# Squares of the first four attention row tiles taken in the state-space program instead of at the head of the attention program

## The chip, the cores and the metric

The kernel runs on the eight cores of one Trainium2 chip. Each core works by itself on its own half of one of the four prompt sequences (2048 tokens) and on 16 of the 128 sample tokens; there is no exchange between cores. The time is the device time in microseconds (us) of the slowest core.

## The reference, cut to what matters

One layer of a hybrid decoder with D_MODEL 1024. What the change touches is the norm at the entrance of the layer, which both branches start from:

```
def rms_norm(x, g):
    xf = x.astype(jnp.float32)
    y = xf * lax.rsqrt(jnp.mean(xf * xf, axis=-1, keepdims=True) + NORM_EPS)
    return (y * g.astype(jnp.float32)).astype(x.dtype)

h = rms_norm(x, norm1_g)
proj = h @ w_in                       # q | k | v | u | gates
attn_out = attend(q, k, v, sinks)     # window of 128, 8 heads, 2 kv heads
ssm_out  = s5_branch(u, ...)          # scan, y = Re(C h) + D u, gelu, GLU
merged = (sigmoid(gates[..., :D_MODEL]) * (attn_out @ w_branch_attn)
          + sigmoid(gates[..., D_MODEL:]) * (ssm_out @ w_branch_ssm))
x = x + merged @ w_out
h2 = rms_norm(x, norm2_g)
x = x + (silu(h2 @ w_ffn_gate) * (h2 @ w_ffn_up)) @ w_ffn_down
```

A last rms_norm follows. The inner part of a norm is one sum of squares per token; this document is about who computes that sum for 512 tokens, and when.

## The kernel before, in words

The kernel is two programs that run one after the other on all engines of a core, each in a block of its own; a block ends with a barrier of all engines.

**The first program** (the state layer: `ssm_act`, `ssm_dve`, `ssm_pe`, `ssm_pool`, `ssm_sp`) takes 34 row tiles of x through the norm and the u projection, turns them, and scans them. A list written out by hand, `order`, sets the order of its steps, and each engine walks it. Its last steps are V (state inputs), Y (outputs of the state layer, four steps of four 128x512 banks, `Y` on TensorE and `y_out` with its Gelu on ScalarE), Z (turning the Gelu outputs) and G (the GLU matmuls, Sigmoid on ScalarE in `g_out`). A step Y(q) waits on TensorE for the semaphore `hp`, which VectorE raises at the end of `scan_unit(1, q)`. Once the large DMA of the Toeplitz tiles has landed (`tt_in`), GpSimd (POOL) issues, ahead of their use, the loads of the first four attention row tiles into `xs_f[0..3]` (L1213, semaphores `xa_in0` to `xa_in3`), then the weights `wqk` and six conversions of weight slots to bf16 in DRAM (`cast`, L1162).

**The second program** (`main_act`, `main_dve`, `main_pe`, `main_pool`, `main_sp`) works through four blocks of 512 tokens. The first of them is preceded by its attention alone: norm, q/k/v projection, rotation, scores, softmax, weighted sum, with nothing beside it. Then comes for each block M (gates and merge), O (output projection), F (feed-forward up) and Dn (feed-forward down); the attention of the next block is interleaved with O and F. Within the first attention:

- ScalarE takes the squares of a row tile with a row sum into one column of `st1` (`x_square`, L1806), and after four tiles one square root over the four columns (`x_root`, L1813). Before the change both run in the order: four squares, root, then the square and the root of the 16 sample rows `xsm`, loaded by POOL as the first instruction of this program (L1470).
- VectorE inverts the roots (`x_rinv`, L1544) and scales the row tiles (`x_scaled`, L1553).
- TensorE turns them (`turned`, L2008), ScalarE copies the result (`x_out`, L1822), TensorE projects (`q_proj`, L2018). TensorE's code has all five turns ahead of the first projection.

The square of a tile is written in bf16 to a scrap tile (`sqj`; in the first program `junk`), only its row sum is used. All of SBUF that is not permanent is one tile, `arena`, so most operands read "arena" in the trace. The four kept tiles `xs_f` begin at `AHEAD`, above everything that the second program lays out.

## Time and profile before

| | |
|---|---|
| three runs | 1237.18, 1239.41, 1383.8 us; median 1239.41 |
| the profiled execution, its own time | 1237.4 us |
| span of the slowest core (core 3) in it | 1235.8 us |
| spans of the eight cores | 1227.9 to 1235.8 us |
| TensorE busy | 1035.2 us, 84% |
| VectorE busy | 688.0 us, 56% |
| ScalarE busy | 524.3 us, 42% |
| GpSimd busy | 180.7 us, 15% |
| mean DMA rate | 151 GB/s |

The span runs from a core's first instruction to its last; the execution's own time has 1.6 us more around it. Busy shares are averages over very different stages: the first 280 us are the state layer, the next 90 the first attention, and the rest the four blocks, in which TensorE is nearly always busy.

### The profile page before, as it was taken

The numbers are of one execution on the slowest core, as the hardware profiler recorded it, in microseconds if no ns is written. First come the engines' busy times: TensorE is split into PE (matmuls) and PEld (weight loads), VectorE is DVE, ScalarE is ACT, GpSimd is POOL, SyncE is SP. The second block draws the span as 40 slices with busy tenths as digits, with TensorE's granted clock in tenths as the row PEclk, the third lists the DMA queues.
The fourth block names the chain that finished last, engine by engine and source line by source line (L and its number), as shares of the span: only waits on it lengthen the run. The fifth ranks groups of instructions, "written<-read, shape, count | busy, mean of one in ns | idle before, by whom it ended". The sixth has DMA issues, their size and how long they took to land.

```text
span 1235.8 us, 21464 instructions; the slowest of 8 cores (1227.9 to 1235.8 us)
## 1 busy us (share of the span) xinstructions
PE 1035.2 (84%) x6486; PEld 569.6 (46%) x6486; DVE 688.0 (56%) x1332; ACT 524.3 (42%) x1099; POOL 180.7 (15%) x175
## 2 busy tenths in 40 slices
PE   2867875485559589999999999999999989789995
PEld 1444543253224244444445444444544458368842
DVE  4998697963444345654555655455556444344433
ACT  4866772275455145440536542154644133322202
POOL 0739000101240011120100111010111001000000
PEclk9988897697759789999999999999999999889998
DMA  8446869978549998994792346484334348134422
GB/s 246 139 103 137 171 114 114 170 102 173 103 86 209 161 184 213 166 217 136 222 272 97 123 134 177 159 254 147 103 123 133 124 152 258 52 137 137 138 85 71
DMA packets 56590, 186.67 MB, mean 151 GB/s; under 512 B 12160, under 2 KB 18464, under 8 KB 55296
## 3 DMA queue, kind: packets, MB, share of 16 engines
q1 hardware_dynamic: 43008, 128.88, 35.0%
q0 software_dynamic: 13472, 56.42, 26.4%
q8 instruction: 57, 0.93, 0.3%
q14 instruction: 53, 0.43, 0.1%
HBM read 204.85 MB, written 37.03 MB: 196 GB/s over the span
## 4 chain that ended last, share of the span: by engine, by line
PE 51%; DVE 9%; ACT 6%; issue 5%; DMA 3%; POOL 2%; DVEq 1%; ACTq 0%; POOLq 0%; SPq 0%
PE ps L2174 14%; PE ps L2135 12%; PE ps L2206 10%; PE ps L2152 4%; PE vv L2018 4%; DVE arena L1597 3%; DMA arena<-wcast 3%; ACT arena L1878 2%; POOL arena L1463 2%; PE ps L2190 2%; DVE arena L1608 2%; ACT arena L1967 1%; PE vv L2037 1%; DVE arena L1553 1%; PE ps L2008 1%
## 5 line engine op out<-in xcount | busy, mean ns | idle before, releaser
L2174 PE MATMUL ps<-arena 128*128 128x512 bf16 (+1 forms) x1760 | 316.6, 340 | 0.7 <-ACT arena L1928 0.7
L2174 PEld LDWEIGHTS ps<-arena 128*128 128x128 bf16 x1760 | 171.3, 99 | 131.6 <-issue 4.6
L2135 PE MATMUL ps<-arena 128*128 128x512 bf16 (+1 forms) x800 | 151.6, 346 | 13.4 <-ACT arena L1897 6.7
L2206 PE MATMUL ps<-arena 128*128 128x512 bf16 (+1 forms) x638 | 138.9, 379 | 0.0
L1953 ACT ACTIVATE arena<-ps 128x512 f32<-128x512 f32 (+1 forms) x110 | 56.6, 515 | 169.2 <-PE ps L2174 167.3
L2135 PEld LDWEIGHTS ps<-arena 128*128 128x128 bf16 x800 | 79.5, 100 | 79.7 <-issue 20.9
L1740 DVE SCALAR_TENSOR_TENSOR arena<-ps,arena 128x512 f32<-128x512 f32 (+1 forms) x92 | 63.5, 691 | 92.7 <-PE ps L2206 76.7
L1712 DVE SCALAR_TENSOR_TENSOR arena<-arena,ps 128x512 f32<-128x512 f32 (+1 forms) x110 | 64.3, 585 | 82.2 <-ACT arena L1953 79.6
L1463 POOL TENSOR_TENSOR arena<-arena 128x1024 bf16<-128x1024 f32 x32 | 60.5, 1892 | 307.1 <-DVE arena L1610 307.1
L1716 DVE TENSOR_TENSOR arena<-ps,arena 128x512 bf16<-128x512 f32 (+1 forms) x110 | 64.7, 588 | 62.4 <-PE ps L2174 54.4
L2206 PEld LDWEIGHTS ps<-arena 128*128 128x128 bf16 (+1 forms) x638 | 61.9, 98 | 76.1 <-issue 2.1
L1967 ACT ACTIVATE arena<-arena 128x1024 bf16<-128x1024 f32 (+1 forms) x17 | 17.9, 1054 | 154.2 <-DVE arena L1740 153.3
L2152 PE MATMUL ps<-arena 128*128 128x512 bf16 (+1 forms) x272 | 66.4, 401 | 18.6 <-DMA arena<-wcast 11.9
L465 DVE TENSOR_TENSOR arena<-arena 128x16 f32<-128x16 f32 (+6 forms) x106 | 61.3, 578 | 20.2 <-ACT arena L914 9.6
L1878 ACT ACTIVATE arena<-vv,arena 128x256 f32<-128x256 f32 x128 | 58.9, 474 | 31.2 <-DVE arena L1602 20.0
L991 PE MATMUL ps<-arena 128*128 128x512 bf16 (+2 forms) x272 | 70.6, 407 | 0.0
L982 PE MATMUL ps<-identf,arena 128*128 128x128 f32 (+1 forms) x224 | 34.6, 300 | 42.7 <-DMA mg<-mask_g 18.9
L1660 DVE SCALAR_TENSOR_TENSOR arena<-arena,ps 128x512 f32<-128x512 f32 (+1 forms) x40 | 23.4, 584 | 82.0 <-PE ps L2135 42.2
L1173 POOL TENSOR_TENSOR arena<-arena 128x1024 f32<-128x1024 f32 x24 | 56.3, 2344 | 57.7 <-DVE arena L465 36.4
L1520 POOL DMA_DIRECT2D y<-arena x16 | 8.5, 532 | 369.2 <-DVE arena L1751 369.2
L1691 DVE SCALAR_TENSOR_TENSOR arena<-ps,arena 128x512 f32<-128x512 f32 (+1 forms) x34 | 23.5, 690 | 53.6 <-PE ps L2152 53.4
L1897 ACT ACTIVATE arena<-ps,arena 128x512 f32<-128x512 f32 (+1 forms) x40 | 24.2, 605 | 66.5 <-PE ps L2135 66.4
(247 smaller groups left out, 1476.1 us busy)
## 6 DMA issues: line engine op xcount, KB each, us to landing
arena<-wcast SPq DMA_DIRECT2D x192, 512.0 KB, 4.6
wcast<-wst POOLq DMA_DIRECT2D x48, 512.0 KB, 16.0
arena<-xo POOLq DMA_DIRECT2D x32, 512.0 KB, 10.8
y<-arena POOLq DMA_DIRECT2D x16, 512.0 KB, 4.6
arena<-xp SPq DMA_DIRECT2D x14, 512.0 KB, 5.3
arena<-xo SPq DMA_DIRECT2D x13, 512.0 KB, 5.4
arena<-w_u SPq DMA_DIRECT2D x1, 2048.0 KB, 12.8
arena<-kd SPq DMA_DIRECT2D x8, 256.0 KB, 14.3
```

The costliest lines, as they stand in the source:

```text
L465: e.tensor_tensor(out=o, in0=a, in1=b, op=how).then_inc(S[name], 1)
L991: ins = e.matmul(ps[0:rows, 0:n], lhsT=xnT[x % 2][:, kc, 0:rows], rhs=w[:, kc, :], start=(kc == 0), stop=(kc == 7))
L1463: e.tensor_tensor(out=Pb[:, sl, :], in0=Sx[:, sl, :], in1=dn[:, sl].unsqueeze(2).broadcast_to([128, 4, 256]), op=ALU.mult).then_inc(S["pn" ...
L1712: did(e.scalar_tensor_tensor(out=tg[:, 0:n], in0=th[k % 2][:, 0:n], scalar=1.0, in1=pg[:, 0:n], op0=ALU.add, op1=ALU.mult), "hT")
L1716: did(e.tensor_tensor(out=hT[:, ft, lc:lc + n], in0=pu[:, 0:n], in1=tg[:, 0:n], op=ALU.mult), "hT")
L1740: mk["down", ti, hf, fgp, j] = did(e.scalar_tensor_tensor(out=xv, in0=ps[0:rows, :], scalar=0.5, in1=xv, op0=ALU.mult, op1=ALU.add), "down")
L1878: e.activation(out=Sx[:, i, :], in_=ps[:, h, :], func=AF.Exp, scale=0.125, bias=ngm[:, i:i + 1], accum_out=dn[:, i:i + 1])
L1953: e.activation(out=th[k % 2][:, 0:n], in_=pg[:, 0:n], func=AF.Tanh, scale=0.5).then_inc(S["th"], 1)
L2135: ins = e.matmul(ps[:, 0:n], lhsT=w[:, kc, dc], rhs=x[:, kc, c0:c0 + n], start=(kc == 0), stop=(kc == nk - 1))
L2152: ins = e.matmul(ps[0:rows, :], lhsT=mergedT[:, kc, j * 128:j * 128 + rows], rhs=wo[hf][kc // 4][:, kc % 4, :], start=(kc == 0), stop=(kc ...
L2174: ins = e.matmul(ps[:, 0:n], lhsT=w[:, kc, ff * 128:(ff + 1) * 128], rhs=h2T[:, kc, lc:lc + n], start=(kc == 0), stop=(kc == 7))
L2206: ins = e.matmul(ps[0:rows, :], lhsT=hT[:, fgp * 8 + kc, j * 128:j * 128 + rows], rhs=wd[kc // 4][:, kc % 4, :], start=(kc == 0), stop=(kc ...
```

## The change

Four squares leave the head of the second program and go into the first one, on the same engine.

- A new function `first_squares` on ScalarE stands ahead of `y_out(3)`, the last of the four Y steps. It waits until the u projection of the last row tile is done (its weights' place is then free for the scrap tile `xjunk`) and for the landing of each `xs_f[j]`, and writes the four row sums to four new columns, `xsum`, which lie just below `AHEAD` and so outlive the first program.
- The semaphore `sq1` is now made in the first program and keeps its count, four, into the second.
- In the second program the four calls of `x_square` for the first batch are gone. `x_root(0)` reads `xsum` and writes the first four columns of `st1`; it waits itself for the filling of `st1` with ones (`st_one`) that VectorE does at the start of the program. The square and the root of the sample rows follow as before.

```
+        apos["o"] = at_wu + 1024
+        xjunk = carve([128, D], BF16)
+        assert apos["o"] <= end_wu
+        apos["o"] = AHEAD - 4
+        assert end_kept <= AHEAD - 4, end_kept
+        xsum = carve([128, 4])
...
+            def first_squares():
+                e.wait_ge(S["u"], u_no(SMP) + 1)
+                for j in range(4):
+                    e.wait_ge(S["xa_in%d" % j], 16)
+                    if j:
+                        e.wait_ge(S["sq1"], j)
+                    e.activation(out=xjunk, in_=xs_f[j], func=AF.Square, accum_out=xsum[:, j:j + 1]).then_inc(S["sq1"], 1)
+                    up("sq1")
...
                 elif kind == "Y":
+                    if x == 3:
+                        first_squares()
                     y_out(x)
...
-                if key == (0, 0):
-                    e.wait_ge(S["st_one"], 3)
                 squares_done(e)
...
-                e.activation(out=st1[:, c0:c1], in_=st1[:, c0:c1], func=AF.Sqrt, scale=1.0 / D, bias=EPS).then_inc(S["rms1"], 1)
+                if i == 0:
+                    e.wait_ge(S["st_one"], 3)
+                e.activation(out=st1[:, c0:c1], in_=xsum if i == 0 else st1[:, c0:c1], func=AF.Sqrt, scale=1.0 / D, bias=EPS).then_inc(S["rms1"], 1)
...
-            for i in range(2):
-                for key in batches[i]:
-                    x_square(key)
-                x_root(i)
+            x_root(0)
+            for key in batches[1]:
+                x_square(key)
+            x_root(1)
```

The queues of TensorE, VectorE, GpSimd and SyncE hold the same instructions in the same order as before; only ScalarE's differs, in two places. The first place is ScalarE's queue at the last Y steps of the first program. Before, with the last two banks of Y(2), the four of Y(3) and the sample rows' Gelu:

```order
L890 ACTIVATE arena<-ps6 128x2x16x16 [waits mm6]
L890 ACTIVATE arena<-ps7 128x2x16x16 [waits mm7]
L890 ACTIVATE arena<-ps4 128x2x16x16 [waits mm4]
L890 ACTIVATE arena<-ps5 128x2x16x16 [waits mm5]
L890 ACTIVATE arena<-ps6 128x2x16x16 [waits mm6]
L890 ACTIVATE arena<-ps7 128x2x16x16 [waits mm7]
L954 ACTIVATE arena<-ps4 16x16x16 [waits sq,mm4]
```

The same place after the change:

```order
L894 ACTIVATE arena<-ps6 128x2x16x16 [waits mm6]
L894 ACTIVATE arena<-ps7 128x2x16x16 [waits mm7]
L903 ACTIVATE arena<-arena 128x1024 [waits u,xa_in0]
L903 ACTIVATE arena<-arena 128x1024 [waits xa_in1,sq1]
L903 ACTIVATE arena<-arena 128x1024 [waits xa_in2,sq1]
L903 ACTIVATE arena<-arena 128x1024 [waits xa_in3,sq1]
L894 ACTIVATE arena<-ps4 128x2x16x16 [waits mm4]
L894 ACTIVATE arena<-ps5 128x2x16x16 [waits mm5]
L894 ACTIVATE arena<-ps6 128x2x16x16 [waits mm6]
L894 ACTIVATE arena<-ps7 128x2x16x16 [waits mm7]
L969 ACTIVATE arena<-ps4 16x16x16 [waits sq,mm4]
```

Four squares, each with a wait for a load, now stand between Y(2) and Y(3). The second place is the head of the second program on ScalarE, from the last Sigmoid of the first program to the first copy of a turned tile. Before:

```order
L2258 UNCONDITIONAL_BRANCH [waits barrier_Pool_Activation_PE_DVE_SP_release]
L1806 ACTIVATE arena<-arena 128x1024 [waits xa_in0,st_one]
L1806 ACTIVATE arena<-arena 128x1024 [waits xa_in1,sq1]
L1806 ACTIVATE arena<-arena 128x1024 [waits xa_in2,sq1]
L1806 ACTIVATE arena<-arena 128x1024 [waits xa_in3,sq1]
L1813 ACTIVATE arena<-arena 128x4 [waits sq1]
L1806 ACTIVATE arena<-arena 16x1024 [waits xsm_in,sq1]
L1813 ACTIVATE arena<-arena 128x1 [waits sq1]
L1822 ACTIVATE arena<-ps4 128x8x128 [waits mm4]
```

And after the change:

```order
L2273 UNCONDITIONAL_BRANCH [waits barrier_Pool_Activation_PE_DVE_SP_release]
L1828 ACTIVATE arena<-arena 128x4 [waits sq1,st_one]
L1819 ACTIVATE arena<-arena 16x1024 [waits xsm_in,sq1]
L1828 ACTIVATE arena<-arena 128x1 [waits sq1]
L1837 ACTIVATE arena<-ps4 128x8x128 [waits mm4]
```

The root of the four tiles is now the first instruction after the barrier, and the square of the sample rows, which waits for its own load `xsm_in`, the second.

## Rows read from the trace of the kernel before

**Rows 1.** Cores: span, and mean granted clock of TensorE

```profile
core 3: 1235.8 us, clock 0.923
core 5: 1234.4 us, clock 0.924
```

**Rows 2.** Chain of work that ended last, core 3: start, length, what

```profile
290.53 3.67 DVE arena L1553 x3
...
403.00 33.19 DMA arena<-wcast
```

**Rows 3.** ScalarE in order of time, core 3, steps Y: start, length [idle before]

```profile
226.44 1.28 ACT L890 ACT_TABLE_LOAD   x1 [23.98 <-PE ps L1069]
...
236.09 1.09 ACT L890 ACTIVATE arena<-ps 128x512 f32<-128x512 f32 x2 [0.22 <-PE ps L1069]
247.74 1.08 ACT L890 ACTIVATE arena<-ps 128x512 f32<-128x512 f32 x2 [10.56 <-PE ps L1069]
```

**Rows 4.** TensorE in order of time, core 3, first matmul of Y(3)

```profile
245.24 0.37 PE L1063 MATMUL ps<-arena 128*128 128x256 bf16 x1 [9.24 <-DVE arena L649]
```

**Rows 5.** Loads of the four row tiles (L1213), core 3: issues, time to landing

```profile
L1213 POOL DMA_DIRECT2D arena<-xo x4: 526/546/560, 224.1 to 225.6; - x4
...
DMA to landing us min/median/max: 6.4/8.9/12.0
```

**Rows 6.** ScalarE in order of time, core 3, head of the second program

```profile
282.48 1.28 ACT L1806 ACT_TABLE_LOAD   x1 [0.99 <-DVE arena L1755]
283.78 1.06 ACT L1806 ACTIVATE arena<-arena 128x1024 bf16<-128x1024 f32 x1
...
288.74 0.20 ACT L1813 ACTIVATE arena<-arena 128x4 f32<-128x4 f32 x1
288.88 1.06 ACT L1806 ACTIVATE arena<-arena 16x1024 bf16<-16x1024 f32 x1
...
291.87 1.02 ACT L1822 ACTIVATE arena<-ps 128x1024 bf16<-128x1024 bf16 x1 [1.54 <-PE ps L2008]
```

**Rows 7.** VectorE in order of time, core 3, same place

```profile
289.05 0.18 DVE L1544 RECIPROCAL arena<-arena 128x4 f32<-128x4 f32 x1 [6.64 <-ACT arena L1813]
289.33 4.87 DVE L1553 SCALAR_TENSOR_TENSOR arena<-arena,g1t 128x1024 bf16<-128x1024 f32 x4
294.12 0.15 DVE L1544 RECIPROCAL arena<-arena 128x1 f32<-128x1 f32 x1
294.51 1.27 DVE L1553 SCALAR_TENSOR_TENSOR arena<-arena,g1t 16x1024 bf16<-16x1024 f32 x1 [0.24 <-DVE arena L1544]
```

**Rows 8.** TensorE in order of time, core 3, sample turn and first projections

```profile
295.93 0.36 PE L2008 MATMUL ps<-identb,arena 16*128 16x16 bf16 x8 [0.57 <-DVE arena L1553]
296.22 7.74 PE L2018 MATMUL vv<-arena 128*128 128x512 bf16 x32
...
304.15 2.76 PE L2018 MATMUL vv<-arena 128*128 128x512 bf16 x16
```

**Rows 9.** Load of the sample rows (L1470), core 3: issue, time to landing

```profile
L1470 POOL DMA_DIRECT2D arena<-xs x1: 494/494/494, 282.6 to 282.6; - x1
...
DMA to landing us min/median/max: 5.4/5.4/5.4
```

**Rows 10.** ScalarE in order of time, core 5, head of the second program

```profile
280.21 1.28 ACT L1806 ACT_TABLE_LOAD   x1 [0.99 <-DVE arena L1755]
...
287.14 1.06 ACT L1806 ACTIVATE arena<-arena 16x1024 bf16<-16x1024 f32 x1 [0.48 <-DMA arena<-xs]
```

**Rows 11.** A stretch of the first attention, core 3: busy by engine, PEclk, DMA share, GB/s

```profile
330.00:340.00 10.00, 6.15 (x27) 2.08 (x24) 3.20 (x10) 4.41 (x15) 2.25 (x3) 0.50 0.01 1
```

**Rows 12.** Everything of line L1806, core 3: durations in ns, min/median/max, first and last start

```profile
L1806 ACT ACTIVATE arena<-arena x17: 1047/1056/1070, 283.8 to 822.2; 128x1024 bf16<-128x1024 f32 x16, 16x1024 bf16<-16x1024 f32 x1
...
L1806 ACT ACT_TABLE_LOAD  x1: 1283/1283/1283, 282.5 to 282.5; - x1
```

**Rows 13.** All casts (L1162), core 3: time from issue to landing

```profile
DMA to landing us min/median/max: 6.5/16.0/45.8
```

More of the change, by code:

```diff
@@ L253, in build @@
         end_ssm = apos["o"]
-        apos["o"] = AHEAD
-        assert end_kept <= AHEAD, end_kept
+        apos["o"] = at_wu + 1024
[4 more added lines that the diff above has]
+        xsum = carve([128, 4])
         mkn = carve([128, 256], BF16); mk0 = carve([128, 256], BF16)
@@ L278, in build @@
         apos["o"] = end_ssm
-        sem("xa_in0", "xa_in1", "xa_in2", "xa_in3", "wqk_in", "ahead_in", "g1_in", "param_in", "const_in", "late_in", "wu_in", "wkv_in", "wglu_in", *["cast%d" % i for i in range(13)], "win_out", "h0_in", *["x_in%d" % i for i in range(5)], "wu_s", "wkv_s",
+        sem("sq1", "xa_in0", "xa_in1", "xa_in2", "xa_in3", "wqk_in", "ahead_in", "g1_in", "param_in", "const_in", "late_in", "wu_in", "wkv_in", "wglu_in", *["cast%d" % i for i in range(13)], "win_out", "h0_in", *["x_in%d" % i for i in range(5)], "wu_s", "wkv_s",
             "disc", "disc_act", "powers", "cparts", "bparts", "bdiag", "phasor", "phasor0", "wb", "wd", "kd_zero", "kd_copy", "kd_out", "tt_in",
@@ L1275, in build @@
         sem("xsm_in", *["x1_in%d" % j for j in range(5)], *["y_out%d" % j for j in range(5)], *["w_in%d" % i for i in range(8)], "const2_in",
-            "init", "st_one", "sq1", "rms1", "rin1", "xn2", "xT1", "qkc", "rope", "kwin_f", "qT", "kslot", "mx", "exp", "den", "pn", "pt", "attn",
+            "init", "st_one", "rms1", "rin1", "xn2", "xT1", "qkc", "rope", "kwin_f", "qT", "kslot", "mx", "exp", "den", "pn", "pt", "attn",
             "gate", "mix", "res", "sq2", "rms2", "rin2", "h2T", "th", "hT", "down", "sqf", "rmsf", "rinf", "yn", "kv_out",
```

## The prediction

> **What bounds the kernel there.** I read the views in this order: the cores, the chain of waits, then each engine in order of time around the two places that change. The cores say which one sets the time: core 3, with core 5 1.4 us behind [rows 1]. The chain of core 3 runs through the head of the second program, with VectorE's scaling of the row tiles as its longest piece there, and after the first attention it enters a long piece of weight loads, 33.19 us [rows 2]. So the head of the second program lies on the path, but what is won there passes through a stretch that DMA sets.
>
> At the head, the rows read as one string with no slack. ScalarE loads a table at 282.48, squares from 283.78, takes the root at 288.74 [rows 6]. VectorE, idle 6.64 us until then, inverts at 289.05, scales four tiles from 289.33, turns to the sample rows at 294.12 and scales them from 294.51 [rows 7]. TensorE turns the sample rows at 295.93 and projects from 296.22 [rows 8]. ScalarE's copies of turned tiles, 1.02 us each, start at 291.87 and wait for TensorE [rows 6]. From the table load to the first projection that is 13.74 us.
>
> At the other place ScalarE has nothing to do: after the last Gelu of Y(2), which ends at 237.18, it is idle 10.56 us until 247.74 [rows 3]. TensorE starts Y(3) at 245.24 and was itself waiting for VectorE, 9.24 us [rows 4]. So the scans on VectorE set Y(3), and ScalarE follows.
>
> **What leaves the head.** Four squares with their row sums, 283.78 to 288.74, 4.96 us or 1.24 each [rows 6]. The table load, 1283 ns, does not leave: it is the only one of line L1806, at the first function of the program [rows 12], and that is the root now; it passes to L1813 and still stands behind the barrier and the filling of st1. (If it went too, 1.28 us more would be gained; the range below holds that.) The root then falls at 283.78, VectorE inverts 0.31 us later at 284.09, scales from 284.37 and is through with four tiles at 289.16. If nothing else changed, all that follows would move by 4.96 us. That is the ceiling.
>
> **What comes late next.** The square of the sample rows waits for a load that this program's first instruction on GpSimd issues, and neither moves. It is issued at 282.6 and lands 5.4 us later [rows 9], so at about 288.05. Before, ScalarE was busy until 288.88 and did not notice. Now it is free from about 283.9 and waits. In core 5 the wait shows already: the square starts at 287.14 after 0.48 us idle that this load ended [rows 10]. On core 3 I put the start at 288.2, landing plus some 0.15 us. From that start to the first projection: square 1.24, start of the root to inversion 0.31, inversion to scaling 0.39, scaling to turn 1.42, turn to projection 0.29 [rows 6 to 8], together 3.65 us. The first projection then comes at 291.85 instead of 296.22, **4.37 us** earlier. VectorE's four scalings end at 289.16, before the root of the sample rows, at 288.2 + 1.24 = 289.44, is there to be inverted; they no longer bound. Behind the waiting square on ScalarE stand its root and the five copies of turned tiles. The first turn can be over by about 286.9, so its copy waits for the queue until about 289.6 and is done at 290.7, still ahead of 291.85; no price.
>
> Core 5 gains less. Its first projection was 280.21 + 13.74 = 293.95 and becomes 287.14 + 3.65 = 290.79, 3.16 us. The two spans come out at 1235.8 - 4.37 = 1231.4 and 1234.4 - 3.16 = 1231.2, so core 3 goes on setting the time, just. The bounds of this term are the ceiling 4.96 (load early) and about 2.8 (a load that is 7 us under way: 282.6 + 7 + 0.15 + 3.65 = 293.4).
>
> **What is added in the first program.** Four squares at 1.24, 4.96 us of ScalarE. Their inputs: the four loads are issued from 224.1 to 225.6 and take 6.4 to 12.0 us [rows 5], so the last is there at about 237.6, when ScalarE has just finished Y(2) at 237.18. They would run until 237.18 + 4.96 = 242.1, at the latest about 242.6, and the next Gelu could not start before 247.74: 5 us of cover remain. Cost nothing, and Y(3) does not move. If the cover were gone, each us over it would delay Y(3), Z and all behind. The wait for the last u projection is over long before, and the change issues no DMA. The squares run beside VectorE's scans, which are on the path here. No row shows these two side by side; I bound that from 0 to 0.3 us and take 0.
>
> Gelu's table is the one point that the trace does not show. Of 17 squares of line L1806 only the first has a table load in front, though they run in stretches of Tanh and Sqrt alike [rows 12], and that first one is the first instruction of a block. So I take a Square between two Gelus to need no load.
>
> The Trainium skill ("ScalarE: Activation LUTs", section "Table sets: the hidden batching unit") says that functions are loaded as named sets, that relu, copy, identity and abs are fillers of every set, and that switching back and forth is to be avoided. By its figure for a switch, 2.66 us (section "What ACT_TABLE_LOAD costs"), a second load behind the squares would leave 4.37 - 2.66 = 1.7 us of the gain. The trace's loads take 1.28 us, and its squares speak for no switch at all [rows 12].
>
> **Does the gain reach the end?** Between the first projection and M(0) only chains of small steps run. Their one outer condition is DMA, and in the stretch 330 to 340 the DMA engines carry next to nothing, share 0.01, with TensorE's clock at half, 0.50 [rows 11]. Everything loaded in the long DMA piece [rows 2] is issued after that by instructions of GpSimd and SyncE that stand behind the softmax or behind a weight slot coming free, so it is issued earlier by the same amount and its queue ends earlier too. After it TensorE is the bound. I carry 4.37 us through undiminished. What could add or take some is the time that the clock needs to rise under the projections: the first 32 matmuls took 7.74 us where the next 16 took 2.76 [rows 8], so 2.2 us of the 7.74 are the clock's; I allow a third of that, 0.7 us, each way.
>
> **The sum.** -4.96 + 0.59 (sample rows) + 0 + 0 = -4.37 us. Against the profiled execution, 1237.4 us, this gives 1233.0; against the median of the three runs, 1239.41, it gives 1235.0. I take 1234.0, a third of a per cent less than before.
>
> **Rivals.**
> 1. The gain is spent on the way: the sample rows land later than in this profile (they share the queues with the weight loads of the new program), or the shifted softmax phase meets the end of the first DMA burst. For it: core 5's wait. Against it: on core 3 DMA is empty before the long piece. 0 to 2.8 us remain, time 1235 to 1239. Chance 0.2.
> 2. Gelu's table must be reloaded for Y(3). The load would stand behind the wait for TensorE, as the first one does at 226.44, right after 23.98 us of waiting [rows 3], so its 1.28 us would be on the path, and the gain 3.1 us: 1234.3 to 1236.3. The load ahead of the squares would be hidden. The skill's rule named above is this case. Chance 0.04.
> 3. **Slower.** ScalarE stands in front of Y(3) waiting for the last row tile. The four loads are in GpSimd's queue, the one whose casts take 6.5, 16.0 and up to 45.8 us to land [rows 13]. It decides when the fourth lands later than 247.74 - 1.24 = 246.5, 21 us after its issue against 12.0 measured. With 29 us it would land at 254.6 and Y(3)'s Gelus start at 255.9, 8.1 us late; less the 4.37 that is 3.8 us slower, 1241 to 1243. Chance 0.03.
> 4. The change does not do what it says: the sums are taken early but the chain at the head hangs on something else, VectorE's start for example. Then time stays at 1237 to 1239. The 6.64 us that VectorE waits for the root and for nothing else speaks against it [rows 7]. Chance 0.03.
>
> **How the numbers follow.** The forecast has 0.7 and by its bounds, 2.8 to 4.96 us and 0.7 for the clock, reaches from 1231.7 (off 1237.4) to 1237.3 (off 1239.4). Runs of one kernel differ by 2 us without any change (1237.18 and 1239.41). The range 1229.5 to 1239.5 takes in the forecast with that spread and nearly all of rivals 1, 2 and 4. Two per cent of this kernel are 25 us, about what a measurement of it can tell from no change, and no case comes near: within 2% 0.98, faster 0.01, slower 0.01.
>
> **What the profile after would show.** Four squares between two groups of Gelus, with no table load among them and Y(3)'s first Gelu still preceded by TensorE; idle time ahead of it near 5 us instead of 10.56. At the head: table load, root of four, then an idle time of some 4 us ended by the load of the sample rows. First projection 9.4 us after the table load on core 3 instead of 13.74. The long DMA piece as long as before but about 4 us earlier, and TensorE's busy time in the four blocks unchanged. I would be wrong if Y(3) came later, if the idle time at the head were as long as the squares were, or if the wait for weight loads in M(0) and O(0) grew by what the head gave.

## The result and the profile after

The changed kernel takes 1233.97 us (median of 18 runs), the kernel before 1237.8 us beside it (18 runs). The ratio is 0.9969, 95% interval [0.9958, 0.998], so 3.8 us are gained, by the interval 2.5 to 5.2. The prediction had 4.37 us and 1234.0. Five of the 18 executions of each kernel were slow, with one die at a lower granted clock: the medians hold them, every ratio in this document leaves them out, and of the profiled execution with eight squares, in which four cores fell to such a clock within the blocks, only the stretches ahead of that are used.

**Cores of the changed kernel.** Core 2 is now the slowest; core 3, which set the time in [rows 1], is the fastest. So the profile's own core changed, and no difference of one core between the two pages is the effect of the change.

```profile
core 2: 1232.5 us, clock 0.924
core 3: 1220.1 us, clock 0.930
core 5: 1225.3 us, clock 0.928
```

**ScalarE in the steps Y, core 2**, in order of time (start, length, what, idle time before and who ended it). This answers to [rows 3].

```profile
227.16 1.28 ACT L894 ACT_TABLE_LOAD   x1 [24.80 <-PE ps L1084]
...
236.29 1.08 ACT L894 ACTIVATE arena<-ps 128x512 f32<-128x512 f32 x2 [0.22 <-PE ps L1084]
237.26 1.06 ACT L903 ACTIVATE arena<-arena 128x1024 bf16<-128x1024 f32 x1
238.21 0.20 ACT L903 ACTIVATION_READ_ACCUMULATOR arena<-arena 128x1 f32 x1
...
240.99 1.06 ACT L903 ACTIVATE arena<-arena 128x1024 bf16<-128x1024 f32 x1
241.96 0.19 ACT L903 ACTIVATION_READ_ACCUMULATOR arena<-arena 128x1 f32 x1
247.63 1.09 ACT L894 ACTIVATE arena<-ps 128x512 f32<-128x512 f32 x2 [5.49 <-PE ps L1084]
```

The four squares stand there without a table load and without a wait for their loads, and the Gelu behind them needs none either. Of the idle time, 10.56 us in [rows 3] and 10.57 on core 2 before, 5.49 are left, still ended by TensorE. Over the eight cores 9.0 to 10.6 us became 3.0 to 5.8. From the start of the last two Gelus of Y(2) to the first of Y(3) it is 11.34 us here and was 11.65 in [rows 3]. TensorE starts Y(3) after waiting 8.94 us for VectorE, as in [rows 4].

```profile
245.13 0.37 PE L1078 MATMUL ps<-arena 128*128 128x256 bf16 x1 [8.94 <-DVE arena L653]
```

**Head of the second program on core 2**: ScalarE, VectorE, TensorE. It answers to [rows 6 to 8].

```profile
282.23 1.28 ACT L1828 ACT_TABLE_LOAD   x1 [0.98 <-DVE arena L1770]
283.52 0.21 ACT L1828 ACTIVATE arena<-arena 128x4 f32<-128x4 f32 x1
288.28 1.06 ACT L1819 ACTIVATE arena<-arena 16x1024 bf16<-16x1024 f32 x1 [4.54 <-DMA arena<-xs]
...
289.52 0.20 ACT L1828 ACTIVATE arena<-arena 128x1 f32<-128x1 f32 x1
289.63 3.92 ACT L1837 ACTIVATE arena<-ps 128x1024 bf16<-128x1024 bf16 x5
```
```profile
283.83 0.18 DVE L1559 RECIPROCAL arena<-arena 128x4 f32<-128x4 f32 x1 [1.68 <-ACT arena L1828]
284.11 4.87 DVE L1568 SCALAR_TENSOR_TENSOR arena<-arena,g1t 128x1024 bf16<-128x1024 f32 x4
289.82 0.16 DVE L1559 RECIPROCAL arena<-arena 128x1 f32<-128x1 f32 x1 [0.84 <-ACT arena L1828]
```
```profile
291.94 0.13 PEld L2033 LDWEIGHTS vv<-arena 128*128 128x128 bf16 x2
292.34 7.73 PE L2033 MATMUL vv<-arena 128*128 128x512 bf16 x31 [0.33 <-issue]
```

VectorE's wait for the root fell from 6.64 us [rows 7] to 1.68. What is late next is the sample rows' load: ScalarE waits 4.54 us for it, and VectorE, through with its four tiles, 0.84 us for the root behind it. The load took 5.7 us (5.4 in [rows 9]). The projections' row begins 0.40 us after their first weight load (PEld) and counts 31 matmuls where other cores have 32: one record, the first, is missing here. On a core with all 32, core 3 for example, the first weight load and the first matmul both start at 285.09. So the first projection is read from its weight load, here and in all that follows, and from the table load to it are 9.71 us.

**The same place on core 3** (ScalarE, VectorE, TensorE) shows the other case. The load took 3.9 us, the square of the sample rows was over in time, and VectorE turned from the four tiles to the sample rows without a wait.

```profile
280.47 1.06 ACT L1819 ACTIVATE arena<-arena 16x1024 bf16<-16x1024 f32 x1 [2.66 <-DMA arena<-xs]
...
278.19 4.87 DVE L1568 SCALAR_TENSOR_TENSOR arena<-arena,g1t 128x1024 bf16<-128x1024 f32 x4
282.98 0.16 DVE L1559 RECIPROCAL arena<-arena 128x1 f32<-128x1 f32 x1
...
285.09 7.21 PE L2033 MATMUL vv<-arena 128*128 128x512 bf16 x32
```

The head takes 8.78 us there, which is 13.74 - 4.96: the ceiling. Over the eight cores it takes 8.77 to 10.06, mean 9.21; before the change it took 13.73 or 13.74 on every core.

**Chain of waits of core 2, M(0) and O(0)** (start, length, what), beside [rows 2]:

```profile
367.87 7.56 PE ps L2150 x31
375.49 16.59 DMA arena<-wcast
...
401.20 32.77 DMA arena<-wcast
```

The long DMA piece is as long as before, 32.77 against 33.19 us, and ends 2.2 us earlier. That compares two different cores; the table below has the means of the eight cores in each profiled execution. The span is cut at four starts: of the second program (VectorE's first fill), of the first projection, of M(0), and of F(0), the last three read from their first weight load.

| kernel | second program starts | to first projection | to M(0) | M(0) to end | F(0) starts | mean span |
|---|---|---|---|---|---|---|
| before | 277.85 | 13.95 | 74.6 | 864.2 | 463.7 | 1230.6 |
| changed | 277.94 | 9.43 | 73.7 | 863.9 | 459.1 | 1225.0 |
| changed, again | 278.52 | 9.23 | 73.7 | 864.7 | 459.4 | 1226.2 |
| squares in both places | 277.38 | 14.06 | 74.5 | 864.6 | 462.6 | 1230.6 |
| eight squares | 277.46 | 9.33 | 73.7 | | | |
| twelve squares | 282.84 | 9.39 | 74.1 | 862.4 | 464.0 | 1228.8 |
| squares ahead of Y(0) | 282.85 | 9.22 | 74.2 | 863.3 | 462.6 | 1229.6 |
| no load for sample rows | 278.71 | 8.99 | 74.4 | 863.6 | 458.9 | 1225.7 |
| roots in first program | 278.43 | 7.51 | 71.9 | 865.0 | 455.9 | 1222.9 |
| ... and a tiny Gelu | 278.76 | 7.71 | 72.4 | 865.5 | 456.6 | 1224.3 |
| ... and an early load | 277.10 | 7.03 | 72.4 | 866.6 | 454.6 | 1223.2 |
| the same, all of the reference | 277.42 | 7.03 | 72.2 | 862.5 | 452.7 | 1219.2 |
| that without the tiny Gelu | 278.18 | 7.03 | 72.1 | 864.9 | 454.8 | 1222.2 |
| that with a root at the head | 277.98 | 7.03 | 73.4 | 863.7 | 455.7 | 1222.1 |

The change's own stretch got 4.5 us shorter, F(0) starts 4.6 us earlier, and the mean span is 5.6 us less. In between, the attention is 0.9 us shorter, which no run explains, and the stretch from M(0) to F(0) is 0.7 us longer. The last stretch, from M(0) to the end, differs by up to 4 us among kernels with the same code there, in no order; that is the spread in which single profiles drown the rest.

### The profile page after: what moved, and what is told of

Read it like the earlier page. It is cut to its first block, busy times and chain, and to the rows that moved or that the text cites. A ratio compares the mean times of both kernels' runs of the same rounds, so it can differ in the third digit from the quotient of the medians.

```text
span 1232.5 us, 21377 instructions; the slowest of 8 cores (1220.1 to 1232.5 us)
## 1 busy us (share of the span) xinstructions
PE 1027.3 (83%) x6398; PEld 567.6 (46%) x6486; DVE 689.7 (56%) x1332; ACT 524.6 (43%) x1099; POOL 181.1 (15%) x175
## 4 chain that ended last, share of the span: by engine, by line
PE 50%; DVE 9%; ACT 6%; issue 5%; DMA 4%; POOL 2%; DVEq 1%; ACTq 0%; POOLq 0%; SPq 0%
PE ps L2189 14%; PE ps L2150 10%; PE ps L2221 10%; PE ps L2167 4%; DMA arena<-wcast 4%; PE vv L2033 4%; DVE arena L1612 3%; ACT arena L1893 2%; POOL arena L1478 2%; PE ps L2205 2%; DVE arena L1623 2%; ACT arena L1982 1%; PE ps L2023 1%; PE ps L2128 1%; PE vv L2052 1%
## 5 line engine op out<-in xcount | busy, mean ns | idle before, releaser
L2189 PE MATMUL ps<-arena 128*128 128x512 bf16 (+1 forms) x1730 | 312.9, 339 | 2.3 <-ACT arena L1943 0.7
L2150 PE MATMUL ps<-arena 128*128 128x512 bf16 (+1 forms) x792 | 149.4, 344 | 14.8 <-DMA arena<-wcast 7.2
L2221 PE MATMUL ps<-arena 128*128 128x512 bf16 (+1 forms) x626 | 138.1, 379 | 0.6
L2167 PE MATMUL ps<-arena 128*128 128x512 bf16 (+1 forms) x264 | 64.7, 397 | 20.5 <-DMA arena<-wcast 12.9
L469 DVE TENSOR_TENSOR arena<-arena 128x16 f32<-128x16 f32 (+6 forms) x106 | 58.8, 555 | 19.6 <-ACT arena L927 9.0
```

Source lines behind the costliest of these rows:

```text
L469: e.tensor_tensor(out=o, in0=a, in1=b, op=how).then_inc(S[name], 1)
L2150: ins = e.matmul(ps[:, 0:n], lhsT=w[:, kc, dc], rhs=x[:, kc, c0:c0 + n], start=(kc == 0), stop=(kc == nk - 1))
L2167: ins = e.matmul(ps[0:rows, :], lhsT=mergedT[:, kc, j * 128:j * 128 + rows], rhs=wo[hf][kc // 4][:, kc % 4, :], start=(kc == 0), stop=(kc ...
L2189: ins = e.matmul(ps[:, 0:n], lhsT=w[:, kc, ff * 128:(ff + 1) * 128], rhs=h2T[:, kc, lc:lc + n], start=(kc == 0), stop=(kc == 7))
L2221: ins = e.matmul(ps[0:rows, :], lhsT=hT[:, fgp * 8 + kc, j * 128:j * 128 + rows], rhs=wd[kc // 4][:, kc % 4, :], start=(kc == 0), stop=(kc ...
```

## The experiments

Each ratio below is to the kernel before on the same chip, whose medians were 1236.1 to 1238.3 us. The ratios can be compared with each other, the times less well.

**The changed kernel again**, to see how far its own time moves.

> The changed kernel again, beside the three that follow, so that they can be compared with it on one chip. Theory 1: ratio to before 0.996 to 0.998 as measured already, and the start of the second program to the first projection 9.0 to 10.3 us. Theory 2 (the eight squares of the run above were faster than the change because of chance between chips): here the change comes out near 0.996.

Measured: 1233.68 us, 0.9961 [0.9946, 0.9977], the head at 9.23 us. Two measurements of one kernel lie 0.0008 apart, 1 us.

**Squares in both places.** The added half alone: four squares ahead of Y(3), and the head works as before.

```
+            for n in range(4):
+                e.activation(out=sqj, in_=xs_f[n], func=AF.Square, accum_out=st1[:, n:n + 1])
             x_root(0)        # in_=st1[:, c0:c1] again
```

> The squares are taken in both places: four ahead of Y(3), unused, and four again at the head of the second program, where root and order are as before the change. This leaves only the added half of the change. Theory 1 (the prediction: the added squares are hidden, the whole gain comes from the head): time as before the change, ratio 0.998 to 1.002; idle of ScalarE ahead of Y(3) 5 to 6 us instead of 9 to 10.6; table load to first projection 13.7 us on every core. Theory 2 (the added squares disturb VectorE's scans or Y(3) and the head gave more than 4.4 us): 1 to 2 us slower than before, with Y(3) later against the end of Y(2). Theory 3 (the gain comes from something else in the changed program, not from the missing squares at the head): faster than before by 2 us or more.

Measured: 1236.36 us, ratio 0.9992 [0.9977, 1.0007]. The second program starts no later (277.38) and its head takes 14.06 us, as before (13.95). So the added squares cost nothing that shows, and the gain comes from the head.

**Eight squares, twelve squares.** Four or eight more of the same squares ahead of Y(3), to find where the cover ends.

```
+                for n in range(4):      # range(8) for twelve
+                    e.activation(out=xjunk, in_=xs_f[n % 4], func=AF.Square, accum_out=xsum[:, n % 4:n % 4 + 1])
                 for j in range(4):      # the change's own four
```

> As the change, with the four squares ahead of Y(3) taken twice, eight in all, 9.9 us. Theory 1 (ScalarE's idle time of 9.0 to 10.6 us is all cover): Y(3)'s first Gelu at most 0.9 us late, idle ahead of it 0 to 0.6 us, time as with the change within 1 us (ratio to before 0.996 to 0.998). Theory 2 (something waits for ScalarE earlier than Y(3)'s Gelu does, so cover is smaller than it looks): 2 to 5 us slower than the change.

> As the change, with the squares ahead of Y(3) taken three times, twelve in all, 14.9 us. Theory 1: 4.3 to 5.9 us more than the cover, all of it on the path, so Y(3)'s Gelu starts 4.3 to 5.9 us late and the time is 4 to 6 us above the change, about 1 us slower than before (ratio 0.999 to 1.003). Theory 2 (what comes after Y(3), the turns of Z and the GLU, takes up part of a delay): less than 2 us above the change.

Measured: eight 1231.29 us, 0.9958 [0.9937, 0.9979]; twelve 1234.18 us, 0.998 [0.9969, 0.9991]. ScalarE of core 2, with eight squares and then with twelve:

```profile
245.18 1.06 ACT L909 ACTIVATE arena<-arena 128x1024 bf16<-128x1024 f32 x1
...
246.99 1.08 ACT L894 ACTIVATE arena<-ps 128x512 f32<-128x512 f32 x2 [0.66 <-PE ps L1090]
```
```profile
248.97 1.06 ACT L909 ACTIVATE arena<-arena 128x1024 bf16<-128x1024 f32 x1
250.02 2.04 ACT L894 ACTIVATE arena<-ps 128x512 f32<-128x512 f32 x4
```

With eight, 0.66 us of idle time is left on this core and TensorE still ends it: the cover that the prediction put at 5 us holds one more set of 4.96. With twelve, the Gelu of Y(3) follows a square at once, all four banks in one row: ScalarE is now what is late. The eight cores say the same. From TensorE's first matmul of Y(3) to the end of its last Gelu the mean is 5.86 us before, 5.86 in the changed kernel, 5.85 with eight squares and 9.66 with twelve. The second program starts 4.9 us later than in the changed kernel. In the time it shows less clearly, and neither expectation has its size: the ratio is 0.0022 (2.7 us) above that of eight squares, and the mean of all core spans 4.0 us. No stretch shows where part of the 4.9 us would be given back; the spread of the last stretch is as large as what is missing.

**No load for the sample rows.** The sample rows are taken from the first row tile, which is there already; the sample rows' result is therefore not the reference's.

```
-                    e.wait_ge(S["xsm_in"], 16)
-                e.activation(... in_=(xsm if key[1] == 4 else xs_f[n % 4])[0:rows, :], func=AF.Square ...)
+                e.activation(... in_=xs_f[n % 4][0:rows, :], func=AF.Square ...)
```

> As the change, but the first attention takes 16 rows of the first row tile in place of the sample rows, for the square and for the scaling, so nothing at the head waits for the load of the sample rows (the sample rows' attention is left out by this). Theory 1 (that load takes back 0.6 us on the core of the profile and 0 to 2 us on others): table load to first projection 8.8 us on every core instead of 8.8 to 10.1, ScalarE idle there under 0.5 us, and the time 0.5 to 1 us below the change. Theory 2 (the spread over the cores is something else, for example the clock or the start of instruction queues): the distance stays at 8.8 to 10.1.

Measured: 1232.09 us, 0.9952 [0.9936, 0.9968]. ScalarE of core 2:

```profile
284.53 0.21 ACT L1826 ACTIVATE arena<-arena 128x4 f32<-128x4 f32 x1
284.64 1.04 ACT L1817 ACTIVATE arena<-arena 16x1024 bf16<-16x1024 f32 x1
```

The wait is gone, and from the start of the second program to the projection it is 8.99 or 9.00 us on every core, against means of 9.43 and 9.23 in the changed kernel's two profiles. So the sample rows' load gives back 0.2 to 0.4 us on average, and 1.3 on the worst core (10.28), and with it goes all of the difference between the cores at the head. Its interval overlaps that of the changed kernel, so the time alone can't show this.

**Squares ahead of Y(0).** The prediction's rival 3 made real: the same change with the squares at a place that comes before the loads have landed.

```
-                    if x == 3:
+                    if x == 0:
                         first_squares()
```

> The changed kernel with its four squares ahead of Y(0) instead of Y(3). The last of the four row loads lands at about 237.5 us and Y(0) starts well ahead of that, so ScalarE, which works in order, stands in front of Y(0) until the loads are there. Theory A (the prediction's rival 3, in its full size): ScalarE waits from about 228 to 238 us for DMA, the squares end near 242.5, and Y(0) to Y(2), which would have been done by 236, start there; their Gelus, some 6 to 8 us of ScalarE, push Y(3)'s and with it the start of the second program by 6 to 12 us; 1240 to 1246 us, ratio 1.001 to 1.007. Theory B (the Gelus of Y(0) to Y(2) are off the path as much as the squares are, because TensorE and VectorE reach Y(3) late anyway): Y(3)'s last Gelu is less than 2 us late and the ratio is that of the changed kernel, 0.996 to 0.998.

Measured: 1236.8 us, 0.9999 [0.9987, 1.0011]. ScalarE of core 3:

```profile
229.49 1.06 ACT L903 ACTIVATE arena<-arena 128x1024 bf16<-128x1024 f32 x1 [30.33 <-DMA arena<-xo]
...
236.18 1.06 ACT L903 ACTIVATE arena<-arena 128x1024 bf16<-128x1024 f32 x1 [1.04 <-DMA arena<-xo]
237.14 0.19 ACT L903 ACTIVATION_READ_ACCUMULATOR arena<-arena 128x1 f32 x1
237.34 1.28 ACT L894 ACT_TABLE_LOAD   x1
238.64 2.06 ACT L894 ACTIVATE arena<-ps 128x512 f32<-128x512 f32 x4
...
250.87 1.08 ACT L894 ACTIVATE arena<-ps 128x512 f32<-128x512 f32 x2 [0.22 <-PE ps L1084]
```

ScalarE stands ahead of Y(0) for each row tile in turn and starts the first Gelu at 238.64, 12.4 us later than in the changed kernel (226.29 on this core). Over the eight cores the idle time ahead of Y(3) makes up for nearly all of it: the last Gelu of Y(3) ends at 250.41 on average, against 250.25 in the changed kernel. And yet the second program starts 4.9 us later (282.85), and the whole gain of the head, 4.7 us, is gone. Theory A had the end of Y(3) wrong, theory B had it right and missed what follows.

What follows is TensorE. It stood 11 to 13 us without work while ScalarE waited, and now runs from Y(0) to the sample rows' outputs without the long wait ahead of Y(3). Behind that it pauses, with nothing that it waits for by the trace, on all eight cores; core 7:

```profile
256.19 0.20 PE L1094 MATMUL ps<-arena 128*16 128x16 bf16 x2 [5.70 <-issue]
```

Such pauses add up to 3.9 us a core here, against 0.3 and 1.1 in the changed kernel's two profiles; what they are is told below, at the slowest core. They are most of the 4.9 us. So the same four squares are worth 4 us at one place and nothing at another one group of Gelus earlier, because their inputs had not landed; but the price came through TensorE's pauses and not through late Gelus. That the missing wait ahead of Y(3) brings the pauses is argued from this one kernel, not shown.

**Roots in the first program, with and without a tiny Gelu.** The root and the inversion of the four sums go to the first program as well, and the sample rows' inverse is kept from there, so no square or root is left at the head. In these two runs and the next the sample rows' norm factor is not the right number. With the tiny Gelu (one column) the Gelu table is loaded ahead of the wait of Y(3), without it behind.

```
+                e.activation(out=xsum, in_=xsum, func=AF.Sqrt, scale=1.0 / D, bias=EPS)
+                e.activation(out=xtiny, in_=R16[:, 0:1], func=AF.Gelu_apprx_tanh)   # second version only
...
+            e.reciprocal(out=xsum, in_=xsum)                            # VectorE, end of the first program
-            x_root(0)
-            for key in batches[1]: x_square(key)
-            x_root(1)
```

> As the change, and the root and the inversion of the four sums are taken in the first program too (root on ScalarE behind the squares, inversion on VectorE behind the sample state), the sample rows' inverse root is kept from the first program, which has it already, and the head of the second program has no square, root or inversion left: VectorE scales at once, and the sample rows as soon as their load has landed. Theory 1 (a root costs a table load, and the Gelu behind it a second one that stands behind its wait for TensorE): start of the second program to the first projection 7.3 to 7.9 us instead of 9.0 to 10.3, and Y(3)'s Gelus 1.3 us late; net 0 to 1 us below the change. Theory 2 (the skill's figure of 2.66 us for a switch, from ScalarE: Activation LUTs, section What ACT_TABLE_LOAD costs): Y(3)'s Gelus 2.7 us late, and the time 0 to 1 us above the change.

> As the run before, with one Gelu of 128x1 behind the root, so that Gelu's table is loaded again while ScalarE is idle and not behind Y(3)'s wait. Theory 1 (only what stands behind the wait costs): Y(3)'s Gelu not late, 1.3 us below the run before, 1.5 to 2.3 us below the change (ratio to before 0.994 to 0.9965). Theory 2 (squares, root and two loads, 8.1 us, are more than the cover on the cores with 9.0 us): no gain over the run before.

Measured: 1228.16 us, 0.9925 [0.9912, 0.9938] without the tiny Gelu, 1230.15 us, 0.994 [0.9928, 0.9953] with it. ScalarE of core 3 ahead of Y(3), without and with:

```profile
241.26 1.28 ACT L911 ACT_TABLE_LOAD   x1
242.56 0.21 ACT L911 ACTIVATE arena<-arena 128x4 f32<-128x4 f32 x1
245.29 1.28 ACT L899 ACT_TABLE_LOAD   x1 [2.53 <-PE ps L1091]
246.58 2.07 ACT L899 ACTIVATE arena<-ps 128x512 f32<-128x512 f32 x4
```
```profile
241.54 1.28 ACT L914 ACT_TABLE_LOAD   x1
242.83 0.20 ACT L914 ACTIVATE arena<-arena 128x1 f32<-128x1 f32 x1
245.74 1.09 ACT L900 ACTIVATE arena<-ps 128x512 f32<-128x512 f32 x2 [2.71 <-PE ps L1094]
248.07 1.09 ACT L900 ACTIVATE arena<-ps 128x512 f32<-128x512 f32 x2 [1.24 <-PE ps L1094]
```

Without the tiny Gelu the load does stand behind the wait, 1.28 us, and yet from TensorE's release to the end of Y(3) it is 3.36 us (245.29 to 248.65), and 3.42 us with it (245.74 to 249.16): with the table there, ScalarE does two banks and waits 1.24 us for TensorE to finish the other two. The load fills that hole. Over the eight cores it takes from TensorE's first matmul of Y(3) to the end of its last Gelu 5.90 us without and 5.87 with it. So the price that the prediction's rival 2 set, 1.28 us on the path, is nothing here. Both expectations of the first of these runs had priced it, at 1.28 or 2.66 us, and missed; that of the second had it 1.3 us faster, and its ratio is the higher one, by less than the intervals can tell.

**An early load for the sample rows.** SyncE issues it in the first program, into a place that is free by then.

```
+            e.dma_start(out=xsm[0:NS, :], in_=xs).then_inc(S["xsm_in"], 16)   # SyncE, first program
-            e.dma_start(out=xsm[0:NS, :], in_=xs).then_inc(S["xsm_in"], 16)   # GpSimd, second program
```

> As the run before, with the load of the sample rows issued by SyncE in the first program behind the two state outputs, into a place that is free there, so that nothing at the head of the second program waits for a load. Theory 1: start of the second program to the first projection 7.3 us on every core, 0.2 to 0.7 us below the run before, 6 us below the kernel before the change (ratio 0.993 to 0.9955). Theory 2 (the load sits behind the state outputs, which took 27 to 30 us to land, and comes no earlier than now): like the run before.

Measured: 1229.85 us, 0.9929 [0.99, 0.9958]. The head takes 7.03 us on every core.

**The same with all of the reference computed, and two variations.** VectorE copies the sample rows' inverse aside in time. The first has the tiny Gelu; the second leaves it out; the third adds one root of a single column at the head, off everybody's way.

```
+            e.tensor_copy(out=xsri[0:NS, :], in_=ssv[SMP % 5][0:NS, :])    # VectorE, behind root_inverse(33)
...
+            e.activation(out=xtiny, in_=xtiny, func=AF.Sqrt, scale=0.0, bias=EPS)   # third: behind the copies
```

> The four squares, their root and their inversion all in the first program, a tiny Gelu between root and the wait of Y(3) so that the Gelu table is loaded while ScalarE is idle, the sample rows' inverse kept from the first program, and the sample rows loaded by SyncE in the first program. Nothing of the computation is left out. What is left at the head of the second program is the load-free path of VectorE's scaling, transposes, copies, projection. Theory A (each operation taken off the head's chain is worth its own length, and the end keeps it): from the start of the second program to the first projection 7.0 to 7.8 us on every core, against 9.0 to 10.3 in the changed kernel and 14 before; no table load of ScalarE ahead of the first exponential, so the stretch from the first projection to M(0) is 1.3 to 2.3 us shorter as well; against before 0.991 to 0.994, 1227 to 1231 us. Theory B (beyond the change, the waits for weights in M(0) and O(0) or the end's core-to-core spread take over): M(0) starts as early as A says, but the ratio stays at 0.995 to 0.998.

> The same without the tiny Gelu: the root leaves its own table loaded, and ScalarE has to load the Gelu table behind Y(3)'s wait for TensorE. The prediction's rival 2 priced this at 1.28 us on the path. Theory A (the last two pairs of banks of Y(3) are paced by TensorE, and ScalarE idles over a microsecond between them, so the load is absorbed): the load stands behind the wait with 1.28 us, but the last Gelu of Y(3) ends within 0.3 us of the version with the tiny Gelu, and the ratio to before is the same within 0.0005. Theory B (rival 2): every later milestone is 1.3 us later, ratio 0.001 higher.

> The version with the tiny Gelu and the early load, plus one square root of a single column by ScalarE behind its last copy of transposed rows in the head of the second program (its result is not used; the kernel computes all of the reference). It brings back only that ScalarE has the root's table loaded when the first exponential comes. Theory A (1.28 us of the 2 us that the stretch from first projection to M(0) lost is the table load of Exp ahead of the first exponential, which a root in the head forces): the table load is back directly ahead of the first exponential, M(0) starts 1.3 to 1.8 us later than without the root, spans the same amount longer. Theory B (the stretch got shorter for another reason, for example that the copies or VectorE's work stand in another order): a table load is seen but M(0) starts within 0.4 us of the version without it.

Measured, beside 1236.06 us for the kernel before: 1227.48 us, 0.9934 [0.9914, 0.9955]; without the tiny Gelu 1227.17 us, 0.9933 [0.9917, 0.995]; with the root 1225.8 us, 0.992 [0.9903, 0.9937]. What is left of the head in the first of them, core 3, VectorE and TensorE:

```profile
276.72 6.06 DVE L1579 SCALAR_TENSOR_TENSOR arena<-arena,g1t 128x1024 bf16<-128x1024 f32 x5 [0.40 <-issue]
```
```profile
282.93 0.35 PE L2033 MATMUL ps<-identb,arena 16*128 16x16 bf16 x8 [0.17 <-DVE arena L1579]
283.21 5.12 PE L2043 MATMUL vv<-arena 128*128 128x512 bf16 x19
```

The head is VectorE's five scalings and little else, 7.03 us. Leaving out the tiny Gelu changes nothing in Y(3), 5.90 us against 5.89 over the eight cores, which settles rival 2's price a second time; the two ratios alone, each good to 0.002, could not. The first exponential on core 3, in the first version and in the one with the root:

```profile
305.36 0.47 ACT L1906 ACTIVATE arena<-vv,arena 128x256 f32<-128x256 f32 x1 [2.87 <-DVE arena L1628]
```
```profile
307.64 1.28 ACT L1906 ACT_TABLE_LOAD   x1 [3.18 <-DVE arena L1628]
```

The root brings back a table load ahead of the first exponential, 1.28 us, and the stretch from first projection to M(0) goes from 72.2 to 73.4 us; the changed kernel has 73.7. So most of the 1.5 us that this stretch had lost is this load: a root at the head costs a second load later, in the softmax. But the forecast that spans grow by as much failed: the mean of all core spans is 1220.2 us with the root and 1220.1 without, and 1222.1 in the version without the tiny Gelu, which should be equal to the first. Differences of 1 to 2 us between such kernels can't be read from the time; they can from the stretch.

## Why the prediction was right, and where not

**Four squares leave, 4.96 us.** Held exactly: 8.78 us from table load to projection, where the ceiling said 13.74 - 4.96, on four of the eight cores. The table load did pass to the root.

**The sample rows give back 0.59 us.** The mechanism held: every core waits for this load, 2.6 to 4.9 us. The step from the square to the projection, worked out as 3.65 us, is 3.66 on core 2 (288.28 to 291.94) and 3.66 on core 5. What was off is the landing, core by core. For core 3 the prediction worked out 9.4 us and it was 8.78, since the load took 3.9 us and not 5.4. For core 5 it had 10.6 in all and the head took 10.06, since the square began 6.4 us after the table load and not 6.9. ScalarE's first copy waited for the queue as the prediction said, and at no price. The profile puts TensorE's wait ahead of turning the sample rows on core 2 down to the copies (1.50 us, ended by L1837), but the turn starts 1.42 us after VectorE's scaling, as it did before. On average 13.73 - 9.21 = 4.52 us are gained at the head, so 0.44 are given back.

**The added squares cost nothing.** Shown twice: squares in both places measure 0.9992, and the cover left is 5.49 us where 5 was said (3.0 on the core that had least). The prediction had no row for squares beside VectorE's scans and took 0 from a bound of 0.3 us. From VectorE's L618 to the start of L649, which releases Y(3), it takes 9.35 us on core 3 before (234.63 to 243.98), and the same code takes 9.35 on core 2 of the changed kernel (234.52 to 243.87), beside the squares: no slowing shows. The second program starts at 277.85 before and at 277.38 to 278.52 in the three profiled executions with four squares there.

**Gelu's table needs no reload.** Held; the trace after shows square and Gelu side by side. The Trainium skill ("ScalarE: Activation LUTs", "Table sets: the hidden batching unit") warns of switching back and forth between sets. Where the experiments did switch, root between Gelus, the trace has the load at 1.28 us for each switch and the operation behind it 0.01 to 0.02 us later, so a switch is 1.28 us here and not 2.66; and both times it fell into time that ScalarE had free. The 1.28 us that rival 2 charged were in the wrong place: its load stands behind the wait, but TensorE paces what follows. That a wait ends just before an operation does not put the operation on the path; one has to see whether the engine waits again before the group is done.

**The gain reaches the end.** The milestones and the mean span carry it: 4.5 us at the head, 4.6 at F(0), 3.8 and 4.8 in the two timings. The waits for weights in M(0) and O(0) add up to 18.9 us a core before and 19.6 after, so they took 0.7 at most; rival 1 stays small. That the long piece would stand about 4 us earlier is seen in the means and not on the two slowest cores, where it is 1.8 at its start and 2.2 at its end. The reason is the next point.

**Core 3 goes on setting the time, just.** This step failed. Core 3 fell to 1220.1 us and core 2 rose from 1229.6 to 1232.5. What makes a core slow in one run is not its place: a pause of TensorE inside the first program's last steps, with no wait named by the profile, strikes other cores in every run. Kernel before, core 3, and changed kernel, core 2:

```profile
263.27 2.41 PE L1093 MATMUL vv<-identf,arena 128*128 128x128 f32 x11 [2.76 <-issue]
```
```profile
263.02 2.25 PE L1108 MATMUL vv<-identf,arena 128*128 128x128 f32 x11 [2.49 <-issue]
```

Two cores besides had it before (1.94 and 1.83 us), and in the changed kernel no other had more than 0.4. It stands at the same matmul each time, the sixth of a group of 16. The DMA records of the traces point to what it waits for. One queue, q8, is marked "instruction" and brings blocks of 16 KB, in this stretch about every 10 us. On core 3 before, such a block lands at 261.74, 1.53 us ahead of the pause's end, and on core 2 of the changed kernel at 261.60, 1.42 us ahead. The fourteen profiled executions have 62 pauses of more than 0.5 us there and at the sample rows' outputs, and in all 62 a block of q8 landed 0.9 to 1.6 us before TensorE went on. So the pauses look like late loads of TensorE's own instructions. That is read from the traces alone; no run changed it, and it isn't all of the spread. The sum survived, because a gain that all cores have alike moves the maximum of eight by its mean.

**Rival 3, slower,** did not come: the last row tile was there 12.2 us after its issue, and nobody waited. Placed ahead of Y(0), ScalarE does stand and wait and the whole gain is gone, though not by the late Gelus of Y(3) that rival 3 priced. Rival 4 did not come either; VectorE's wait went with the squares.

**The forecast of the median** was 1234.0 and it is 1233.97. That it is so close is luck. It is the middle between 1233.0 and 1235.0, worked out from one execution (1237.4) and from a median of three of which one, 1383.8, was slow, so that 1239.41 is just the larger of the other two. The kernel before came out at 1237.8; less 4.37 that is 1233.4. The gain of 4.37 us is what was tested, and it lies within the measured 2.5 to 5.2.

## What to carry to other kernels

Work at the head of a program that needs only its inputs is worth its length when moved into idle time of the same engine, and no more than to the next thing that is late there; look for that in the loads that the head issues itself. Before you move it, compare the landing of its inputs with its new place: ahead of Y(0), where they had not landed, it cost as much as the move gained. If one goes further, take the root along with the squares and load the sample rows early: the head is 2.4 us shorter again, the softmax is free of a table load, and the kernel that computes all of the reference reached 0.9933 and 0.9934 of the time before.

## What the runs showed of the hardware that was not expected

- With no square and no root at the head, ScalarE loads a table ahead of the first copy of the second program, 1.28 us and hidden behind VectorE's scalings, and the exponential that follows 25 us later has no load. Core 3 of the version that computes all of the reference:

```profile
279.25 1.28 ACT L1850 ACT_TABLE_LOAD   x1 [3.83 <-PE ps L2033]
280.54 3.94 ACT L1850 ACTIVATE arena<-ps 128x1024 bf16<-128x1024 bf16 x5
```

- The load of 16 rows at the head took 3.7 to 6.1 us over the eight cores of one execution; it took 3.9 on core 3 and 5.7 on core 2, while four loads of 128 rows in a row took 5.2 to 10.8 and 6.6 to 12.2 on the same two cores.
- TensorE pauses at one matmul of the first program's end, on changing cores, for up to 3.7 us (5.7 at the sample rows' outputs with the squares ahead of Y(0)), and goes on 0.9 to 1.6 us after a 16 KB block has landed on the queue marked "instruction".
